# Cross attention of prompt and sample group: two looped stages become one unrolled stage

### What is the reference?

```python
mqh = mq.reshape(B, L, H_M, D_M)
s = jnp.einsum('blhd,bmhd->bhlm', mqh, mem_k, preferred_element_type=F32) * (D_M ** -0.5)
p = jax.nn.softmax(s, axis=-1)
mo = jnp.einsum('bhlm,bmhd->blhd', p.astype(mem_v.dtype), mem_v)
```

### What does the change do?

The two stages become one, without hardware loops and with one barrier fewer. It has eight steps; step c works on token chunk c of the prompt and on sequence c of the sample group, interleaved in one order for each engine. The division of the prompt's probabilities by their sum moves from DVE to POOL. The prompt's queries are read in place, where POOL copied them before; the sample group's queries are laid out once, for all sequences. All keys are evicted by ACT through one PSUM tile, where ACT and DVE evicted one half each. The sample group's transposed probabilities, its products and its output share one PSUM tile.

```diff
@@ sweep(), phase_cross_prompt() and phase_cross_sample() are removed; kept lines of them are shown without a sign @@
...
+def phase_cross(g):
...
+        q = g.sb(ctx, "e_q", [P, NSEQ, H_M, ROW])
...
+        ktp, s_sc = g.ps(ctx, "e_ktp", [P, H_M, P]), g.ps(ctx, "e_sc", [P, N_MEM])
+        shared = g.ps(ctx, "e_shared", [P, MT + 2, P])
+        s_ptp, ov, ot = shared[:, 0:MT, :], shared[:, MT, :], shared[:, MT + 1, :]
...
             @block.sync
             def _(sp):
+                for b in range(NSEQ):
+                    ks = io["cache_mem_k"][b].rearrange("(m p) h d -> p m (h d)", p=P)
+                    vs = io["cache_mem_v"][b].rearrange("(m p) h d -> p m (h d)", p=P)
+                    if b >= 2:
+                        sp.wait_ge(k_turned, MT * (b - 1))
+                    sp.dma_start(kin[b % 2][:], ks).then_inc(k_in_ok[b % 2], 16)
+                    if b >= 2:
+                        sp.wait_ge(valued, TILED * (b - 1))
+                    sp.dma_start(vin[b % 2][:], vs).then_inc(v_in_ok[b % 2], 16)
             @block.gpsimd
             def _(pool):
+                nc.gpsimd.memset(q[:], 0.0).then_inc(zeroed, 1)
+                pool.wait_ge(zeroed, 1)
+                src = g.br[:, 4:8, TP:T].rearrange("p h (b q) -> p b h q", b=NSEQ)
+                nc.gpsimd.tensor_copy(q[:, :, :, 0:LSEQ], src).then_inc(q_ok, 1)
+                for n in range(UNITS):
+                    x = n % 2
+                    pool.wait_ge(recip, n + 1)
+                    nc.gpsimd.tensor_tensor(prob[x][:], prob[x][:], rsum[:, x, :].unsqueeze(2).broadcast_to([P, 2, N_MEM]),
+                                            ALU.mult).then_inc(normed, 1)
             @block.tensor
             def _(pe):
+                def scores(n):
+                    c, x = divmod(n, 2)
+                    if n >= 2:
+                        pe.wait_ge(exped, n - 1)
                     for h in range(2):
+                        mm = nc.tensor.matmul(sc[x][:, h, :], g.br[:, 4 + 2 * x + h, tokens(c)], g.mem_kt[:, 2 * x + h, :],
                                               start=True, stop=True)
                     mm.then_inc(scored, 1)
+                def turn(n):
+                    x = n % 2
+                    pe.wait_ge(normed, n + 1)
...
                     mm.then_inc(turned, 1)
+                def products(n):
+                    c, x = divmod(n, 2)
+                    pe.wait_ge(pt_ok, n + 1)
+                    if x == 0 and c > 0:
+                        pe.wait_ge(o_read, c)
...
+                def turn_keys(b, m):
+                    i = MT * b + m
+                    if m == 0:
+                        pe.wait_ge(k_in_ok[b % 2], 16 * (b // 2 + 1))
+                    if i > 0:
+                        pe.wait_ge(k_ok, i)
+                    for h in range(H_M):
+                        mm = nc.tensor.transpose(ktp[:, h, :], kin[b % 2][:, m, h * DM:(h + 1) * DM], g.ident[:])
+                    mm.then_inc(k_turned, 1)
+                def sample_scores(b):
+                    if b == 0:
+                        pe.wait_ge(q_ok, 1)
+                    else:
+                        pe.wait_ge(s_exped, b)
+                    pe.wait_ge(k_ok, MT * (b + 1))
+                    for m in range(MT):
+                        for h in range(H_M):
+                            nc.tensor.matmul(s_sc[h * ROW:(h + 1) * ROW, m * P:(m + 1) * P], q[:, b, h, :],
+                                             kts[:, m, h, :], start=True, stop=True, skip_group_check=True).then_inc(s_scored, 1)
+                def sample_turn(b):
+                    pe.wait_ge(s_exped, b + 1)
+                    if b > 0:
+                        pe.wait_ge(s_out_ok, b)
+                    for m in range(MT):
+                        mm = nc.tensor.transpose(s_ptp[:, m, :], s_prob[:, m * P:(m + 1) * P], g.ident[:])
+                    mm.then_inc(s_turned, 1)
+                def sample_products(b):
+                    pe.wait_ge(v_in_ok[b % 2], 16 * (b // 2 + 1))
+                    pe.wait_ge(s_pt_ok, b + 1)
+                    for m in range(MT):
+                        for h in range(H_M):
+                            nc.tensor.matmul(ov[h * ROW:(h + 1) * ROW, :], s_pt[:, m, h * ROW:(h + 1) * ROW],
+                                             vin[b % 2][:, m, h * DM:(h + 1) * DM], start=(m == 0), stop=(m == MT - 1),
+                                             skip_group_check=True).then_inc(valued, 1)
+                def sample_back(b):
+                    pe.wait_ge(on_ok, b + 1)
+                    nc.tensor.transpose(ot, on[:], g.ident[:]).then_inc(ot_ok, 1)
+                scores(0)
+                scores(1)
+                turn_keys(0, 0)
+                turn_keys(0, 1)
+                sample_scores(0)
+                turn(0)
+                for c in range(NCH):
+                    more = c + 1 < NCH
+                    if more:
+                        scores(2 * c + 2)
+                    turn(2 * c + 1)
+                    sample_turn(c)
+                    if more:
+                        turn_keys(c + 1, 0)
+                    products(2 * c)
+                    if more:
+                        turn_keys(c + 1, 1)
+                        scores(2 * c + 3)
+                    sample_products(c)
+                    if more:
+                        turn(2 * c + 2)
+                        sample_scores(c + 1)
+                    products(2 * c + 1)
+                    sample_back(c)
...
+                def exps(n):
+                    x = n % 2
+                    act.wait_ge(maxed, n + 1)
+                    if n >= 2:
+                        act.wait_ge(turned, n - 1)
+                        act.wait_ge(recip, n - 1)
...
                 def output(c):
+                    act.wait_ge(out_ok, 2 * c + 2)
+                    nc.scalar.copy(g.br[:, 4:8, tokens(c)], o[:]).then_inc(o_read, 1)
+                def keys(b, m):
+                    act.wait_ge(k_turned, MT * b + m + 1)
+                    if b > 0:
+                        act.wait_ge(s_scored, TILED * b)
+                    nc.scalar.copy(kts[:, m], ktp[:]).then_inc(k_ok, 1)
+                def sample_exp(b):
+                    act.wait_ge(s_maxed, b + 1)
+                    if b > 0:
+                        act.wait_ge(s_turned, b)
+                        act.wait_ge(s_recip, b)
+                    nc.scalar.activation(s_prob[:], s_sc, ACT.Exp, bias=s_nmax[:], scale=scale, accum_out=s_ssum[:])\
+                        .then_inc(s_exped, 1)
+                exps(0)
+                exps(1)
+                keys(0, 0)
+                keys(0, 1)
+                sample_exp(0)
+                for c in range(NCH):
+                    more = c + 1 < NCH
+                    if more:
+                        exps(2 * c + 2)
+                        keys(c + 1, 0)
+                    if c > 0:
+                        output(c - 1)
+                    if more:
+                        keys(c + 1, 1)
+                        exps(2 * c + 3)
+                        sample_exp(c + 1)
                 output(NCH - 1)
             @block.vector
             def _(dve):
+                def maximum(n):
+                    x = n % 2
+                    dve.wait_ge(scored, n + 1)
+                    if n >= 2:
+                        dve.wait_ge(exped, n - 1)
                     nc.vector.tensor_reduce(nmax[:, x, :], sc[x][:], AX.X, ALU.max).then_inc(steps, 1)
+                    dve.wait_ge(steps, n + 1)
                     nc.vector.tensor_scalar(nmax[:, x, :], nmax[:, x, :], -scale, None, ALU.mult).then_inc(maxed, 1)
+                def inverse(n):
+                    x = n % 2
+                    dve.wait_ge(exped, n + 1)
+                    if n >= 2:
+                        dve.wait_ge(normed, n - 1)
+                    nc.vector.reciprocal(rsum[:, x, :], ssum[:, x, :]).then_inc(recip, 1)
+                def place(n):
+                    x = n % 2
+                    dve.wait_ge(turned, n + 1)
+                    if n >= 2:
+                        dve.wait_ge(out_ok, n - 1)
                     nc.vector.tensor_copy(pt[x][:], ptp[x][:]).then_inc(pt_ok, 1)
+                def sample_maximum(b):
+                    dve.wait_ge(s_scored, TILED * (b + 1))
+                    if b > 0:
+                        dve.wait_ge(s_exped, b)
...
+                def sample_inverse(b):
+                    dve.wait_ge(s_exped, b + 1)
+                    if b > 0:
+                        dve.wait_ge(on_ok, b)
+                    nc.vector.reciprocal(s_rsum[:], s_ssum[:]).then_inc(s_recip, 1)
+                def sample_place(b):
+                    dve.wait_ge(s_turned, b + 1)
+                    if b > 0:
+                        dve.wait_ge(valued, TILED * b)
+                    nc.vector.tensor_copy(s_pt[:], s_ptp[:]).then_inc(s_pt_ok, 1)
+                def sample_norm(b):
```

(211 more changed lines are left out.)

### Where does the old version spend its time?

The page is one execution under the profiler, slowest core; times in us unless marked ns, Lnnn a source line. Parts: engine busy times, 40 slices in busy tenths (PEclk is TensorE's granted clock), DMA queues, the critical chain, the costliest instruction groups (busy, mean ns, idle before and its releaser), DMA issues. The chain is left out here.

```text
span 3400.7 us, 60108 instructions
## 1 busy us (share of the span) xinstructions
PE 3116.0 (92%) x22058; PEld 2824.1 (83%) x22058; DVE 1240.9 (36%) x2305; ACT 975.8 (29%) x1945; POOL 928.3 (27%) x825
## 2 busy tenths in 40 slices
PE   7999998997898998688999999999895999998997
PEld 6999998996896998556888766666695999998997
DVE  6433333324307332554111122223345433333335
ACT  5333332001101111354100144444335333332002
POOL 0444442333220221022111112112072444442331
PEclk8999999998898999999999999999897999999998
DMA  6222224211112212311111399999542222214212
GB/s 224 77 76 76 76 83 146 96 57 37 28 28 61 56 38 66 100 50 42 38 50 47 109 303 306 300 303 299 194 118 96 77 76 76 76 63 172 96 58 80
DMA packets 312588, 369.95 MB, mean 109 GB/s; under 512 B 24608, under 2 KB 209388, under 8 KB 311156
## 3 DMA queue, kind: packets, MB, share of 16 engines
q1 hardware_dynamic: 301012, 352.12, 32.0%
q0 software_dynamic: 11424, 15.76, 1.7%
HBM read 321.58 MB, written 46.20 MB: 108 GB/s over the span
## 5 line engine op out<-in xcount | busy, mean ns | idle before, releaser
L801 PE MATMUL u_b<-xc_hi_f,u_w_hi 128*128 128x272 f32 x2464 | 717.7, 291 | 35.4 <-DVE br L900 15.1
L801 PE MATMUL u_b<-xc_hi_f,u_w_lo 128*128 128x272 f32 x2464 | 715.8, 290 | 0.0
L801 PE MATMUL u_b<-xc_lo_f,u_w_hi 128*128 128x272 f32 x2464 | 712.1, 289 | 0.0
L801 PEld LDWEIGHTS u_b<-xc_hi_f,u_w_hi 128*128 128x128 f32 x2464 | 466.6, 189 | 36.9 <-issue 36.9
L801 PEld LDWEIGHTS u_b<-xc_lo_f,u_w_hi 128*128 128x128 f32 x2464 | 467.4, 190 | 0.0
L801 PEld LDWEIGHTS u_b<-xc_hi_f,u_w_lo 128*128 128x128 f32 x2464 | 466.3, 189 | 0.0
L770 POOL TENSOR_TENSOR u_w_lo<-br,u_w_hi 128x512 fp32r<-128x512 f32 x231 | 298.4, 1316 | 336.4 <-ACT u_w_hi L822 336.4
L900 DVE TENSOR_TENSOR br<-br,u_b 128x272 f32<-128x272 f32 x440 | 184.5, 436 | 552.2 <-PE u_b L801 545.3
L834 ACT COPY br<-u_b 128x272 f32<-128x272 f32 x352 | 126.5, 386 | 424.4 <-PE u_b L801 423.2
L1082 DVE SCALAR_TENSOR_TENSOR br<-f_acc,br 128x1092 f32 x80 | 103.6, 1295 | 323.7 <-PE f_acc L214 323.7
L2983 PEld LDWEIGHTS d_ktp<-ident_sb,br 128*128 128x128 f32 x1024 | 116.0, 143 | 77.5 <-DMA br<-cache_fox_k 36.0
(11 more groups left out here) (444 smaller groups left out, 6324.0 us busy)
## 6 DMA issues: line engine op xcount, KB each, us to landing
br<-cache_fox_k SPq DMA_DIRECT2D x256, 256.0 KB, 5.8
br<-cache_fox_v SPq DMA_DIRECT2D x256, 256.0 KB, 6.6
hid_d<-br SPq DMA_DIRECT2D x44, 544.0 KB, 3.2
mem<-w_ffn_down SPq DMA_DIRECT2D x80, 256.0 KB, 2.9
mem<-w_out SPq DMA_DIRECT2D x24, 512.0 KB, 4.1
mem<-w_ffn_gate SPq DMA_DIRECT2D x11, 1024.0 KB, 5.7
br<-w_ffn_up SPq DMA_DIRECT2D x11, 1024.0 KB, 5.4
br<-w_ffn_gate SPq DMA_DIRECT2D x11, 1024.0 KB, 5.6
```

The lines of the kernel that those rows point to most:

```text
L801: mm = nc.tensor.matmul(dst, wt[:, q, k, :], src[:, q, k, :], start=(k == 0 and x == 0 and q not in (3, 6)), stop=(k == H - 1 and x == 2), ...
```

### What were the times without the change?

| what | value |
|---|---|
| time, median of 3 runs (lowest, highest) | 3413.34 us (3412.54, 3414.04) |
| span of the profiled execution | 3400.7 us |
| PE / PEld busy, share of the span | 92% / 83% |
| DVE / ACT / POOL busy | 36% / 29% / 27% |
| granted TensorE clock, mean of the span | 0.958 |

### What happened to the run time?

New time over old: 1.0018, so close to no change.

| what | before | after |
|---|---|---|
| time, median of 20 runs each, taken together (lowest, highest) | 3409.24 us (3401.33, 3414.94) | 3414.01 us (3409.36, 3422.24) |
| ratio after to before, 95% interval | | 1.0018 (1.0011 to 1.0024) |
| profiled execution: own time / span | not given / 3400.7 us | 3415.79 / 3413.8 us |
| the stage, from ACT's first table load to the last output copy | 95.0 us | 104.4 us |

The kernel became slower by 0.18%, which is 3409.24 x 0.0018 = 6.1 us; the two medians differ by 4.8 us. The executions of one kernel spread by over 10 us, so the two profiled spans are compared stage by stage.

A forecast was written before the change was run, and what follows sets the result against it. The prediction took both stages as bound by handoffs between engines, PE nearest to full. A first part of 10 us, seven steps of 12 and a last of 6 gave 100 to 101 us against 95: 3419 us, range 3404 to 3434.

The forecast's parts named there:

- PE alone would set a step of 7.35 us: Merged step: two prompt units at 2.35 us and one sequence at 2.65 us of PE; alone, the stage would shrink some 30 us.
- PE waits three times in each step: Merged step: PE waits 2.0, 1.2 and 2.9 us for other engines, 1.6 us of its work running under them; about 12 us.
- POOL's division takes 1.316 us: Before PE's transposes in each merged step: POOL's 128x512 division priced at 1.316 us from the nearest row.
- The stage takes 100 to 101 us: Whole merged stage: first part 10 us, seven steps of 12 and a last of 6, against 95 us before.
- The strongest way to the other side: Merged step falls to 10.5 us, stage to 90, time to 3408 us or less; faster overall given 0.2.
- a trip through POOL that is hidden: One POOL trip in the merged step is hidden after all: step 10.5 us, stage 90; faster overall given 0.2.
- POOL at DVE's rate: POOL multiplies as fast as DVE in the merged step: step 10.5 us, stage 90; faster overall given 0.2.

### Why was the prediction right, and what in it was off?

The forecast was 5.5 us more (3419 us from the 3413.34 then known), and 6.1 us were measured (ratio 1.0018, 1.0011 to 1.0024; 3414.01 against 3409.24 us). **The main cause:** in the merged steps PE waits for work that stands late in another engine's order, and those waits use up what merging the two stages could have gained; the granted clock, which falls with them, adds the rest. Two changes of order alone, DVE's inverses of the sums and ACT's output copy placed earlier, took the stage from 104.4 to 70.1 us (95.0 in the kernel before) and the time to 0.9922 of the kernel before. With the order left as it was and PE's waits filled with matmuls that nobody reads, so that the clock stayed up, the stage took 94.4 us and the time was 0.9991 of the kernel before instead of 1.0018: the order's waits by themselves make the merged stage as long as the two were, and the other 10.0 us are the clock's.

- *PE alone would set a step of 7.35 us.* Right. With both orders changed the step was 7.84 us, with PE busy for 7.49 of it.
- *PE waits three times in each step, 2.0, 1.2 and 2.9 us, less 1.6 us of its own work under these waits, which makes a step of 11.9 us.* Right in kind: the three waits are there, for the engines that were named. The forecast leaves 4.5 us of idle PE a step; in the step from 1401.55 us it idles for 0.47, 1.31 and 1.90 us, 3.7 in all. With the waits filled, so that the clock was full, the step was 11.36 us. Against that, DVE's inverses placed earlier brought the full-clock step to 9.33 us, ACT's copy placed earlier to 9.88, both to 7.84. The two single gains, 2.03 and 1.48 us, add to 3.51, and both together gave 3.52: the waits lie one after the other in one chain.
- *POOL's division takes 1.316 us.* Mis-sized: the row was that of a subtraction of two full operands, and the division by a broadcast inverse took 1.039 us. Twice 0.28 us in each step is 0.55, about what lies between the forecast 11.9 and the 11.36 us. A row nearer in form stood in the trace before: the prompt's attention, in a later stage, multiplies by a broadcast inverse on POOL at half the width (L2403, 128x256), in 0.612 us. Twice that, 1.22 us, would have been the closer estimate.
- *The stage takes 100 to 101 us.* It took 104.4 us. The step that failed is the sum's silence on the clock: it priced PE's 7.35 us at the full clock in all its steps. From the second step to the seventh the steps took 11.93 to 15.32 us at a mean clock of 0.72 to 0.95, and holding the clock at 1.00 saved 10.0 us of the stage. With POOL's price put right the forecast's sum would have been about 96 us (100 less seven steps of 0.55), near the 94.4 us measured with the clock held, and so a forecast of about 1 us more. The two misses had opposite signs, 4 and 10 us, and partly cancelled: that the forecast came within a microsecond of the measured difference is luck.
- *The strongest way to the other side was a trip through POOL that is hidden, or POOL at DVE's rate.* The first is shown: with the inverses moved earlier, which hides the trips, the time was 0.9943 of the kernel before. The second stays open. The division put back on DVE, at 0.692 us and with PE's waits filled, gave a step of 11.52 us instead of 11.36, but it also took DVE's time. An estimate from the 1.039 and 0.692 us is 0.7 us a step less, or 5 us of the stage, if both trips stay in the chain; what the clock would have done then was not tried.

The stage grew by 9.4 us between the two single traces, the time by 6.1 (3.8 to 8.2) over 20 runs. The clock's fall differs from step to step, and other stages differ by some us between executions, so no closer agreement is to be expected from one trace of each. What unrolling and the barrier saved were worth by themselves was not tried.

### What carries over to other kernels?

When two pipelines are merged into one instruction order per engine, write the steady step out engine by engine and look for an instruction that others wait for and that stands behind one with a later input: here three lines placed earlier were worth 34 us of a 104 us stage. Count PE's work and the handoffs behind it, and then price PE's work at the lower granted clock as well, if gaps are left in every step; here the clock cost 10 us, more than the whole change in time. The trace before gave little warning: in the sample stage, from 1420 to 1428 us, gaps of up to 1.0 us left the clock at 1.00. Moving an operation to an idle engine was worth nothing by itself here: with the division back on the busier engine the step was 11.52 against 11.36 us.

### What did the runs show of the hardware?

The granted clock went back to its lower level (1.2 of 2.4 GHz) again and again in the kernel after, so that each of the six steps shown holds some time at it, although PE never idled for more than 2.0 us at a time in them, with its idle time split over two or three waits. In the step from 1401.55 us the fall came after the 1.90 us wait: the second unit's products, 1.2 us after its end, took 1.89 us, the first unit's eight before it 1.13. Fewer waits in a step mostly left the clock up: with one wait of 1.82 us in a step of 9.33 us, and with waits of 0.61 and 1.89 us in a step of 9.88 us, it stayed at 1.00 in five of six steps and was 0.84 and 0.85 in the sixth. The kernel before kept 1.00 from 1412 to 1440 us, in its sequences, with about as little PE work, 5.30 us busy in 8, but in gaps of 0.5 to 1.0 us. Extra matmuls in the gaps held PE up nowhere in the steps and gave 10.0 us back. The Trainium skill, on the page "TensorE: Matmul & The Clock Gate", section "A second HAM failure mode: psum-queue depth-cycling", tells of a kernel whose short, frequent pauses of PE let the clock gate swing between half and full rate; the trace agrees, with steps at a mean of 0.72 to 0.95 against 1.00 when filled.

POOL's division by a broadcast operand took 1.039 us for 128x512, DVE's 0.692, a ratio of 1.50. The Trainium skill, "GPSIMD Engine Reference", section "Elementwise — side-by-side cycle accounting", gives 1.96 for a `tensor_tensor` addition of 2048 fp32 elements; the division with its broadcast operand came out lower here, and the measurement decides. POOL's subtraction of two full operands of the same size takes 1.316 us in the trace before; whether the broadcast, the operation or the output type makes that difference was not tried.
